# The down products of the previous block, moved between the gate and the up products of a block, in a decoder step on 8 cores

## The chip, the cores and the metric

One Trainium2 chip, all 8 of its cores. Every core runs the same program on its own 128 tokens and its own decode sequence, and no core waits for another. The metric is the device time of the slowest core in microseconds, here the median of several executions.

## What is computed

One layer of a decoder trunk: RMSNorm, one combined input projection, an mLSTM head group and a pooling group, an output projection with residual, then RMSNorm, a SwiGLU FFN with residual, and a final RMSNorm. The change lies in the FFN and what follows it:

```
x = x + jnp.einsum('btc,cd->btd', mix, w_out).astype(x.dtype)
h2 = rmsnorm(x, g_ffn)
a = jnp.einsum('btd,df->btf', h2, w_gate)
bu = jnp.einsum('btd,df->btf', h2, w_up)
x = x + jnp.einsum('btf,fd->btd', jax.nn.silu(a) * bu, w_down).astype(x.dtype)
...
y_prompt = rmsnorm(xp, g_final)
```

D_MODEL is 1024, the FFN is 2816 wide, everything is float32.

## The kernel before, in words

Each core has 128 prompt tokens and one decode token, 129 columns in all. The FFN's width is cut into 22 blocks of 128 (`FT` = 22, f = 0 to 21). A block f has three weight chunks of 512 KB, gate, up and down, which SyncE loads in that order into 20 slots. A slot is filled again when the work on the chunk in it is done (`chunk_used`): for gate and up that is the last product that reads it, for down it is the decode token's step `acc_s`.

**TensorE.** Gate and up of a block are 8 float32 products each of 128x129 (`plain`, line 1183; each shows as two matmul records). They go into two neighbouring PSUM banks of three pairs taken in turn (`GU_BANK`). The products of down are split into a high and a low part of both operands: `down(f)` (from line 1428, products on line 1441) has three terms, `hid_hi` by `wd_hi`, `hid_hi` by `wd_lo` and `hid_lo` by `wd_hi`, each into two halves of the output, so 6 products of 128x512. They add into the two banks from `Y_BANK` over all blocks. Before its first product `down(f)` waits for `hid_split` (f + 1), which VectorE raises when `hid_lo(f)` is written, and for `wd_split` (f + 1).

**ScalarE and VectorE.** For block f from 3 on, ScalarE makes `sig` from gate's bank as soon as gate is done (line 760). VectorE makes `prod` = gate x sig (line 1139), then waits for up and makes `hid` (line 1146). ScalarE copies its high part, `hid_hi` (764), VectorE subtracts to get `hid_lo` (1152). Then ScalarE makes `wd_hi` of block f + 1 (743), VectorE `wd_lo` of block f + 1 (1108), and after it the decode token's product with down's rows, `acc_s` (line 1119, in block 0 line 1116), one instruction for each block. Both engines do their work strictly in this order. `acc_s` runs late in the first blocks, as a table says: in the round of f = 5 VectorE does two of them, and in that of f = 7 again two; from f = 8 on each round does its own.

```
SAMPLE_IN = {0: (), 1: (), 2: (0,), 3: (1,), 4: (2,), 5: (3, 4), 6: (5,), 7: (6, 7)}
```

**The order on TensorE.** It is the order in which the loop is written. Up to f = 1 there are gate and up alone. At f = 2 come gate(2), up(2), down(0), down(1). From f = 3 to 20 a block is gate(f), up(f), down(f-1). After up(21) come the residual of the decode token (line 1454) and of the prompt (1450, 8 products of 128x128 by the identity), down(20), the first half of the decode token's column sums (`sample_sums`, line 1459, which wait for all 22 `acc_s` by `s_prod`), down(21), and the second half of the sums. The final norm follows on ScalarE and VectorE (lines 771 to 784).

Of the kernel before, what the change touches and what calls it, by code (L numbers as in the profile page):

```python
# [33 lines left out]
FT = 2816 // P  # L34
# [75 lines left out]
def trunk_program():  # L110
# [176 lines left out]
    with ExitStack() as ctx:  # L287
# [5 lines left out]
        for stage, names in STEPS.items():  # L293
            counter, value = sem(stage), 0
            for name in names.split():
                name, _, times = name.partition("*")
                ev[name] = counter
                step_value[name] = [value + i + 1 for i in range(int(times or 1))]
                value = step_value[name][-1]

        def at(name, nth=0):

            return ev[name], step_value[name][nth - 1]
# [53 lines left out]
        def chunk_in(j):  # L357

            return ring_in[slot(j)], 16 * fill(j)
# [23 lines left out]
        def weights(j):  # L383

            return raw_chunk(j).rearrange("p (k n) -> p k n", n=P)
# [26 lines left out]
        DOWN_FIRST = 2  # L412
# [765 lines left out]
        def _(pe):  # L1178
            def plain(out, j, mov, ks, begin=True, end=True):

                w = weights(j)
                for i, k in enumerate(ks):
                    ins = pe.matmul(out, w[:, i, :], mov(k), start=begin and i == 0, stop=end and i == len(ks) - 1)  # L1183
                return ins
# [234 lines left out]
            def sum_of_squares(total, made, added):  # L1419

                pe.wait_ge(added, KT - 2)
                pe.matmul(ps[:, 6, 0:N], ones[:], total[:], start=True, stop=False)
                pe.wait_ge(made, KT)
                return pe.matmul(ps[:, 6, 0:N], ones[:], sq2[:, KT - 1, :], start=False, stop=True)
# [3 lines left out]
            def down(f):  # L1428

                pe.wait_ge(hid_split, f + 1)  # L1430
                pe.wait_ge(wd_split, f + 1)
                if f == 0:
                    pe.wait_ge(*at("ffn_std"))
                terms = ((hid_hi, wd_hi), (hid_hi, wd_lo), (hid_lo, wd_hi))
                if f == FT - 1:
                    order = [(t, i) for i in range(2) for t in terms]
                else:
                    order = [(t, i) for t in terms for i in range(2)]
                for (h, w), i in order:
                    first, last = f == 0 and (h, w) == terms[0], f == FT - 1 and (h, w) == terms[-1]  # L1440
                    ins = pe.matmul(ps[:, Y_BANK + i, :], h[:, f % 3, :], w[:, f % 3, i * W:(i + 1) * W], start=first, stop=last)  # L1441
                    if last:
                        ins.then_inc(half_done, 1)
                if f < FT - 1:
                    ins.then_inc(down_done, 1)

            def residual():

                for n in range(KT):
                    pe.matmul(ps[:, Y_BANK + n // H, n % H * P:(n % H + 1) * P], own(n)[:, CHUNK], ident, start=False, stop=False)  # L1450
# [11 lines left out]
            for f in range(FT):  # L1462
                x_in = xn2n if f >= RAW_FROM else xn2
                for up in range(2):
                    j = J_GU + FFN_CHUNKS * f + up
                    pe.wait_ge(*chunk_in(j))
                    if up == 0:
                        if f >= 3:
                            pe.wait_ge(hid_done, f - 2)
                        elif f:  # L1470
                            pe.wait_ge(resid, KT)
                        if f == RAW_FROM:
                            pe.wait_ge(*at("x_normed"))
                    if f == 0 and up == 0:
                        pe.wait_ge(x_gained, KT - 1)
                        plain(ps[:, GU_BANK[0], 0:N], j, lambda k: xn2[:, k, :], range(KT - 1), end=False)
                        pe.wait_ge(x_gained, KT)
                        pe.matmul(ps[:, GU_BANK[0], 0:N], weights(j)[:, KT - 1, :], xn2[:, KT - 1, :], start=False, stop=True)\
                          .then_inc(gate_done, 1)
                        continue  # L1480
                    plain(ps[:, GU_BANK[f % 3] + up, 0:N], j, lambda k: x_in[:, k, :], range(KT))\
                        .then_inc(gu_done if up else gate_done, 1)
                    if f == 0:
                        sum_of_squares(x_total, x_sq, x_added).then_inc(ev["ffn_ssq"], 1)
                if f == DOWN_FIRST:
                    down(0)
                if f >= DOWN_FIRST and f < FT - 1:
                    down(f - 1)
            pe.wait_ge(hid_done, FT - 2)
            sample_residual()  # L1490
            residual()
            down(FT - 2)
            pe.wait_ge(s_prod, FT)
            pe.wait_ge(hid_done, FT)
            sample_sums(range(0, S_BEFORE))
# [103 lines left out]
```

## Time and profile before

| | |
|---|---|
| median of 3 runs | 277.04 us (276.61 to 277.15) |
| the profiled execution | 276.5 us |
| its span, slowest core (core 1) | 274.9 us |
| spans of the 8 cores | 271.5 to 274.9 us |
| TensorE matmul busy, core 1 | 266.6 us, 97% |
| VectorE busy | 142.5 us, 52% |
| ScalarE busy | 89.4 us, 33% |
| granted TensorE clock, mean, core 1 | 0.990 |

The span runs from the first to the last instruction of a core; the time of the execution holds a little more, 1.6 us here. A share of busy time is a mean over the whole program. For a change in the FFN the stretch from 166 us to the end is what counts, and in it the order in time of a few instructions, so most of what is read is the timeline.

### The profile page before, as it was taken

Reading aid. Unit: us, or ns where it says so; the run is one execution under the profiler, and the core shown is the slowest. Engines: PE = TensorE matmul, PEld = TensorE weight load, DVE = VectorE, ACT = ScalarE, POOL = GpSimd, SP = SyncE. Lnnn points to the kernel's source line nnn. Section 1 sums busy time; section 2 is a strip of 40 time slices with the busy share of each in tenths; the row PEclk is TensorE's granted clock in tenths of the full one; section 3 lists DMA queues with packets and bytes.
Section 4 is the critical chain, followed back from the end, with each engine's and each line's share of the span. In section 5 each row is a group of like instructions: output and inputs, shape, how many; then the busy total and the mean of one; then the engine's idle time right before and its main releaser. Section 6 shows DMA issues by size and latency. Waiting matters only on the chain.

```text
span 274.9 us, 5460 instructions; the slowest of 8 cores (271.5 to 274.9 us)
## 1 busy us (share of the span) xinstructions
PE 266.6 (97%) x1925; PEld 249.5 (91%) x1925; DVE 142.5 (52%) x263; ACT 89.4 (33%) x174; POOL 37.7 (14%) x38
## 2 busy tenths in 40 slices
PE   7699999999999999999999999999999999999993
PEld 7599999999999879999999999999999999999993
DVE  0366417940421439142762166666775757666552
ACT  2575257130423210000323373323224242332433
POOL 2271235522000006101411200000000000000000
PEclk9799999999999999999999999999999999999998
DMA  6999667300099203999999999999999999993002
GB/s 119 276 321 319 220 224 206 99 4 0 5 297 305 82 2 115 217 310 312 327 320 319 89 134 330 343 348 342 334 317 318 337 332 343 345 337 131 1 2 77
DMA packets 19395, 60.89 MB, mean 222 GB/s; under 512 B 3620, under 2 KB 4136, under 8 KB 19368
## 3 DMA queue, kind: packets, MB, share of 16 engines
q1 hardware_dynamic: 18784, 59.48, 70.7%
q10 hardware_dynamic: 584, 1.06, 1.9%
q8 instruction: 16, 0.26, 0.4%
q14 instruction: 11, 0.09, 0.2%
HBM read 59.41 MB, written 1.12 MB: 220 GB/s over the span
## 4 chain that ended last, share of the span: by engine, by line
PE 94%; DMA 3%; ACT 1%; DVE 0%; issue 0%; ACTq 0%; DVEq 0%
PE ps L1183 37%; PE ps L1264 34%; PE ps L1441 11%; PE ps L1403 5%; DMA ring<-w_kv 3%; PE ps L1334 2%; PE ps L1450 1%; ACT xn2n L771 0%; PE ps L1192 0%; PE ps L1353 0%; PE ps L1392 0%; PE ps L1361 0%; PE ps L1341 0%; PE ps L1352 0%; PE ps L1365 0%
## 5 line engine op out<-in xcount | busy, mean ns | idle before, releaser
L1264 PE MATMUL ps<-kv_hi,xh_mov 128*128 128x512 f32 x336 | 63.7, 326 | 2.4 <-ACT kv_hi L610 2.4
L1264 PEld LDWEIGHTS ps<-kv_hi,xh_mov 128*128 128x128 f32 x336 | 53.0, 193 | 7.7 <-issue 2.8
L1183 PEld LDWEIGHTS ps<-xn2n,more 128*128 128x128 f32 x368 | 43.0, 191 | 1.0
L1183 PE MATMUL ps<-xn2n,more 128*128 128x129 f32 x368 | 43.1, 274 | 0.0
L1264 PE MATMUL ps<-kv_lo,xh_mov 128*128 128x512 f32 x168 | 35.5, 321 | 0.0
L1264 PEld LDWEIGHTS ps<-kv_lo,xh_mov 128*128 128x128 f32 x168 | 27.9, 190 | 2.4
L1183 PEld LDWEIGHTS ps<-xn2n,ring 128*128 128x128 f32 x240 | 28.0, 191 | 0.6
L1183 PE MATMUL ps<-xn2n,ring 128*128 128x129 f32 x240 | 28.1, 274 | 0.0
L764 ACT ACTIVATE hid_hi<-hid 128x128 fp32r<-128x128 f32 x22 | 6.8, 311 | 52.9 <-DVE hid L1146 48.3
L536 POOL TENSOR_TENSOR xh_mov<-xh_raw,xh_mov 128x1024 fp32r<-128x1024 f32 (+1 forms) x7 | 16.7, 2388 | 23.0 <-ACT xh_mov L617 23.0
L792 DVE SCALAR_TENSOR_TENSOR kv_lo<-ring,vecs_sb,kv_hi 128x1032 fp32r<-128x1032 f32 (+2 forms) x9 | 11.4, 1282 | 15.4 <-ACT kv_hi L610 15.4
L1108 DVE TENSOR_TENSOR wd_lo<-more,wd_hi 128x1024 fp32r<-128x1024 f32 x12 | 14.7, 1226 | 8.5 <-ACT wd_hi L743 8.5
L1108 DVE TENSOR_TENSOR wd_lo<-ring,wd_hi 128x1024 fp32r<-128x1024 f32 x10 | 12.3, 1225 | 8.2 <-ACT wd_hi L743 8.2
L1183 PE MATMUL ps<-hn,ring 128*128 128x129 f32 (+1 forms) x128 | 16.3, 283 | 0.0
L819 DVE COPY ghist<-ps 128x8 f32<-128x8 f32 x7 | 1.2, 167 | 28.6 <-PE ps L1264 28.6
L1441 PE MATMUL ps<-wd_hi,hid_hi 128*128 128x512 f32 x44 | 15.7, 433 | 0.0
L1183 PEld LDWEIGHTS ps<-hn,ring 128*128 128x128 f32 x128 | 15.4, 191 | 0.2 <-issue 0.2
L1119 DVE SCALAR_TENSOR_TENSOR acc_s<-more,hid,acc_s 128x1024 f32<-128x1024 f32 x12 | 15.3, 1279 | 0.1
L631 ACT ACTIVATE k_hist<-ps 128x512 f32<-128x512 f32 x7 | 4.2, 597 | 31.3 <-PE ps L1264 31.3
L1441 PE MATMUL ps<-wd_lo,hid_hi 128*128 128x512 f32 x44 | 13.9, 393 | 0.0
L1441 PE MATMUL ps<-wd_hi,hid_lo 128*128 128x512 f32 x44 | 13.8, 392 | 0.0
L1152 DVE TENSOR_TENSOR hid_lo<-hid,hid_hi 128x128 fp32r<-128x128 f32 x22 | 6.4, 292 | 13.0 <-ACT hid_hi L764 12.4
(259 smaller groups left out, 370.6 us busy)
## 6 DMA issues: line engine op xcount, KB each, us to landing
more<-w_gu SPq DMA_DIRECT2D x24, 512.0 KB, 15.0
ring<-w_gu SPq DMA_DIRECT2D x20, 512.0 KB, 15.2
more<-w_down SPq DMA_DIRECT2D x12, 512.0 KB, 15.9
ring<-w_down SPq DMA_DIRECT2D x10, 512.0 KB, 15.8
ring<-w_quo SPq DMA_DIRECT2D x8, 512.0 KB, 11.6
ring<-w_kv SPq DMA_DIRECT2D x7, 516.0 KB, 10.2
more<-w_out SPq DMA_DIRECT2D x7, 512.0 KB, 9.5
xh_raw<-x_hist SPq DMA_DIRECT2D x5, 512.0 KB, 6.6
```

Of the source, the lines that this page charges most:

```text
L536: pool.tensor_tensor(xh_mov[j % 3][:, 1, ks], xh_raw[:, j % 3, ks], xh_mov[j % 3][:, 0, ks].bitcast(F32), ALU.subtract).then_inc(xh_lo, 1)
L631: act.activation(k_hist[:, j], ps[:, hist_bank(j), :], ACT.Copy).then_inc(k_evac, 1)
L764: act.activation(hid_hi[:, f % 3, :], hid[:, f % 3, CHUNK], ACT.Copy).then_inc(hid_high, 1)
L792: dve.scalar_tensor_tensor(out=kv_lo[:, j, cols_], in0=raw_chunk(j)[:, cols_], scalar=vec("g_mix", j), in1=kv_hi[:, j, cols_].bitcast(F32) ...
L1108: dve.tensor_tensor(wd_lo[:, f % 3, :], raw_chunk(j_down(f)), wd_hi[:, f % 3, :].bitcast(F32), ALU.subtract)\
L1119: ins = dve.scalar_tensor_tensor(out=acc_s[:], in0=raw_chunk(j_down(f)), scalar=h_s, in1=acc_s[:], op0=ALU.mult, op1=ALU.add)
L1152: dve.tensor_tensor(hid_lo[:, f % 3, :], hid[:, f % 3, CHUNK], hid_hi[:, f % 3, :].bitcast(F32), ALU.subtract)\
L1183: ins = pe.matmul(out, w[:, i, :], mov(k), start=begin and i == 0, stop=end and i == len(ks) - 1)
L1264: ins = pe.matmul(out, tokens(j, x, k), c(w[:, k]), start=first and head, stop=last and w is kv_lo)
L1334: ins = pe.matmul(nv[:, h // 2, h % 2, :], k_hist[:, j, h * P:(h + 1) * P], v_hist[:, j, h, :], start=j == 0, stop=j == HT - 1)
L1403: ins = pe.matmul(ps[:, OUT_BANK[n], 0:N], w[:, k, :], mix[:, k, :], start=begin and k == ks[0], stop=end and k == ks[-1])
L1441: ins = pe.matmul(ps[:, Y_BANK + i, :], h[:, f % 3, :], w[:, f % 3, i * W:(i + 1) * W], start=first, stop=last)
```

## The change

Three edits in the loop over the FFN's blocks, all on TensorE. From f = 3 on, down(f-1) is issued right behind gate(f) and ahead of up(f). At f = 2 down(0) and down(1) stand behind up(2), as before. down(20), which stood behind the residual, is now issued at f = 21 ahead of up(21), so between up(21) and the sums only the residual is left.

```
                     plain(ps[:, GU_BANK[f % 3] + up, 0:N], j, lambda k: x_in[:, k, :], range(KT))\
                         .then_inc(gu_done if up else gate_done, 1)
+                    if f > DOWN_FIRST and up == 0:
+                        down(f - 1)
                     if f == 0:
                         sum_of_squares(x_total, x_sq, x_added).then_inc(ev["ffn_ssq"], 1)
                 if f == DOWN_FIRST:
                     down(0)
-                if f >= DOWN_FIRST and f < FT - 1:
-                    down(f - 1)
+                    down(1)
             pe.wait_ge(hid_done, FT - 2)
             sample_residual()
             residual()
-            down(FT - 2)
             pe.wait_ge(s_prod, FT)
             pe.wait_ge(hid_done, FT)
             sample_sums(range(0, S_BEFORE))
```

The order of the other engines is unchanged. On TensorE, the start of the steady part, f = 2 to 4, before (rows of 16 are gate and up together, the `more` in them is their weight chunk, and each three rows of line 1441 are one down):

```order
L1441 MATMUL ps<-wd_hi,hid_lo 128x512 x2
L1183 MATMUL ps<-xn2n,more_124 128x129 x16
L1441 MATMUL ps<-wd_hi,hid_hi 128x512 x2
L1441 MATMUL ps<-wd_lo,hid_hi 128x512 x2
L1441 MATMUL ps<-wd_hi,hid_lo 128x512 x2
L1183 MATMUL ps<-xn2n,more_132 128x129 x16
```

and the same place on TensorE now:

```order
L1441 MATMUL ps<-wd_hi,hid_lo 128x512 x2
L1183 MATMUL ps<-xn2n,more_124 128x129 x8
L1441 MATMUL ps<-wd_hi,hid_hi 128x512 x2
L1441 MATMUL ps<-wd_lo,hid_hi 128x512 x2
L1441 MATMUL ps<-wd_hi,hid_lo 128x512 x2
L1183 MATMUL ps<-xn2n,more_124 128x129 x8
L1183 MATMUL ps<-xn2n,more_132 128x129 x8
```

The 16 products of a block are parted: 8 of gate, the down of the block before, 8 of up, and gate of the next block follows up at once. At the end of the FFN, TensorE before:

```order
L1183 MATMUL ps<-xn2n,ring 128x129 x16
L1454 MATMUL ps<-x_own_sb,consts_sb 128x8
L1450 MATMUL ps<-consts_sb,x_own_sb 128x128 x8
L1441 MATMUL ps<-wd_hi,hid_hi 128x512 x2
L1441 MATMUL ps<-wd_lo,hid_hi 128x512 x2
L1441 MATMUL ps<-wd_hi,hid_lo 128x512 x2
L1459 MATMUL ps<-ones,acc_s 128x1 x4
L1441 MATMUL ps<-wd_hi,hid_hi 128x512
```

and the same place now:

```order
L1441 MATMUL ps<-wd_hi,hid_lo 128x512 x2
L1183 MATMUL ps<-xn2n,ring 128x129 x8
L1454 MATMUL ps<-x_own_sb,consts_sb 128x8
L1450 MATMUL ps<-consts_sb,x_own_sb 128x128 x8
L1459 MATMUL ps<-ones,acc_s 128x1 x4
L1441 MATMUL ps<-wd_hi,hid_hi 128x512
```

The down that stood between the residual (1450) and the sums (1459) has gone ahead of up(21).

## Rows read from the trace of the kernel before

**Rows 1.** The page: shares of the span in the chain that ended last, by engine.

```profile
PE 94%; DMA 3%; ACT 1%; DVE 0%; issue 0%; ACTq 0%; DVEq 0%
```

**Rows 2.** Waits, TensorE, whole span (waited for: us in total, times, longest us).

```profile
PE ps L1264 <- ACT kv_hi L610: 2.4, 2, 1.4
PE ps L1270 <- POOL half L529: 1.4, 1, 1.4
PE ps L1499 <- ACT s_out L777: 0.7, 1, 0.7
```

**Rows 3.** Timeline near f = 18 to 19 (start us, us, engine, line; in brackets idle before).

```profile
248.48 0.30 PEld L1441 LDWEIGHTS ps<-wd_hi,hid_hi 128*128 128x128 f32 x2
248.51 0.71 PE L1441 MATMUL ps<-wd_hi,hid_hi 128*128 128x512 f32 x2
248.86 0.29 DVE L1146 TENSOR_TENSOR hid<-ps,prod 128x129 f32<-128x129 f32 x1 [0.41 <-PE ps L1183]
...
249.79 0.29 DVE L1152 TENSOR_TENSOR hid_lo<-hid,hid_hi 128x128 fp32r<-128x128 f32 x1 [0.63 <-ACT hid_hi L764]
249.98 3.74 PE L1183 MATMUL ps<-xn2n,more 128*128 128x129 f32 x32
...
253.45 0.30 PEld L1441 LDWEIGHTS ps<-wd_hi,hid_hi 128*128 128x128 f32 x2
```

**Rows 4.** Timeline, f = 5 to 6, where VectorE does two `acc_s`.

```profile
184.58 0.29 DVE L1146 TENSOR_TENSOR hid<-ps,prod 128x129 f32<-128x129 f32 x1 [0.17 <-DVE prod L1139]
185.26 1.99 PEld L1183 LDWEIGHTS ps<-xn2n,more 128*128 128x128 f32 x16
187.17 1.86 PEld L1183 LDWEIGHTS ps<-xn2n,ring 128*128 128x128 f32 x16
187.60 2.67 DVE L1119 SCALAR_TENSOR_TENSOR acc_s<-more,hid,acc_s 128x1024 f32<-128x1024 f32 x2
188.96 0.30 PEld L1441 LDWEIGHTS ps<-wd_hi,hid_hi 128*128 128x128 f32 x2
190.64 0.29 DVE L1146 TENSOR_TENSOR hid<-ps,prod 128x129 f32<-128x129 f32 x1 [0.17 <-DVE prod L1139]
```

**Rows 5.** The same timeline, `hid` of f = 7 and f = 8, with the other two `acc_s` between.

```profile
195.31 0.29 DVE L1146 TENSOR_TENSOR hid<-ps,prod 128x129 f32<-128x129 f32 x1 [0.17 <-DVE prod L1139]
...
201.37 0.29 DVE L1146 TENSOR_TENSOR hid<-ps,prod 128x129 f32<-128x129 f32 x1 [0.17 <-DVE prod L1139]
```

**Rows 6.** Timeline, start of the steady part: gate(3), up(3) and `hid_lo(2)`.

```profile
170.39 3.77 PEld L1183 LDWEIGHTS ps<-xn2n,more 128*128 128x128 f32 x32
...
171.96 0.29 DVE L1152 TENSOR_TENSOR hid_lo<-hid,hid_hi 128x128 fp32r<-128x128 f32 x1 [0.51 <-ACT hid_hi L764]
```

**Rows 7.** Timeline, end of the FFN: behind up(21).

```profile
263.36 0.30 PEld L1454 LDWEIGHTS ps<-x_own_sb,consts_sb 128*128 128x128 f32 x2
...
264.87 1.28 DVE L1119 SCALAR_TENSOR_TENSOR acc_s<-ring,hid,acc_s 128x1024 f32<-128x1024 f32 x1
...
266.63 1.08 PEld L1459 LDWEIGHTS ps<-ones,acc_s 128*128 128x128 f32 x8
```

**Rows 8.** Timeline of core 0: TensorE released by VectorE.

```profile
11.20 1.29 DVE L792 SCALAR_TENSOR_TENSOR kv_lo<-ring,vecs_sb,kv_hi 128x1032 fp32r<-128x1032 f32 x1 [2.03 <-ACT kv_hi L610]
...
12.61 0.53 PEld L1264 LDWEIGHTS ps<-kv_lo,xh_mov 128*128 128x128 f32 x3 [0.30 <-issue]
```

**Rows 9.** Weight chunks issued in 174:176: issue time, and time to landing.

```profile
L460 SPq DMA_DIRECT2D ring<-w_gu x2: 328/448/569, 174.9 to 175.9; - x2
DMA to landing us min/median/max: 7.7/8.9/9.7
```

**Rows 10.** Windows (stretch: length, then busy us of PE, PEld, DVE, ACT, POOL, PEclk, DMA).

```profile
5.00:10.00 5.00, 2.73 (x14) 2.26 (x13) 0.75 (x1) 1.90 (x4) 0.72 (x1) 1.00 0.90 194
10.00:15.00 5.00, 4.88 (x22) 4.47 (x22) 2.23 (x3) 3.21 (x5) 2.85 (x3) 0.66 0.98 327
225.00:262.00 37.00, 37.00 (x287) 35.18 (x286) 24.39 (x39) 12.21 (x24) 0.00 (x0) 1.00 0.67 231
```

More of the change, by code:

```diff
@@ L1482, in _ @@
                         .then_inc(gu_done if up else gate_done, 1)
+                    if f > DOWN_FIRST and up == 0:
+                        down(f - 1)
                     if f == 0:
@@ L1486, in _ @@
                     down(0)
-                if f >= DOWN_FIRST and f < FT - 1:
-                    down(f - 1)
+                    down(1)
             pe.wait_ge(hid_done, FT - 2)
@@ L1491, in _ @@
             residual()
-            down(FT - 2)
             pe.wait_ge(s_prod, FT)
```

## The prediction

> **What bounds it now.** I read the views in this order. The chain that ended last says which engine sets the end: TensorE has 94% of it [rows 1]. The list of TensorE's waits says whether it ever stands still: three entries, none in the FFN [rows 2]: lines 1264 and 1270 are the key and value products and the warm-up at the program's start, line 1499 is the last product of all. So from 166 us on TensorE never waits, and the change, which leaves the number of products as it is, has nothing to win there. It can only make TensorE wait, if what it needs is now needed before it is there. That is read in the timeline, on one block [rows 3]. The reader is to see four distances in it, with "slot" for the start of the weight load with which the next group of products begins:
>
> - A block is 4.97 us (from the load at 248.48 to that at 253.45). Of that one down takes 1.47 (from its first product at 248.51 to the first of gate at 249.98).
> - `hid` starts 0.38 behind the slot that follows up (248.86 less 248.48). Here VectorE waited for up; the bracket names it.
> - `hid_lo` ends 1.22 behind the start of `hid` (249.79 + 0.29 less 248.86).
> - Gate behind a down takes 1.91 from load to load (185.26 to 187.17), up behind gate 1.79 (to 188.96) [rows 4].
>
> A release from VectorE to TensorE is seen on core 0 [rows 8]: `kv_lo` ends at 12.49, the load that waited for it starts at 12.61: 0.12. This is also the price of a wake-up that I use below.
>
> **Before, down had a whole block of slack.** `hid_lo(f)` had to be there behind gate and up of f + 1. VectorE used that slack: in two rounds it has two `acc_s` (2.67 for both) [rows 4]. `hid` of f = 5 started at 184.58 and that of f = 6 at 190.64, 6.06 apart; the same 6.06 stands between f = 7 and f = 8 [rows 5]. With one `acc_s` it is 4.67 (190.64 to 195.31), less than TensorE's 4.97, so VectorE caught up 0.3 per block.
>
> **The change, part by part.**
>
> *In a steady block.* down(f) now stands behind gate(f+1) alone. From the slot behind up(f) to the slot of down(f) there is gate, which here follows products of its own kind: 1.79. `hid_lo(f)` is there at 0.38 + 1.22 + 0.12 = 1.72. Slack 0.07, so no wait. Up is not a whole block ahead any more either: it ends 1.47 later in its block, so `hid` cannot start before that, and the lead that VectorE had is gone. This step costs 0 in the sum, and what hides it is gate's 1.79 alone; what would be late next, were `hid_lo` 0.1 later, is every down from 3 to 20. Its bounds: 0 from below, and from above a wake-up that takes twice the 0.12, which gives 0.05 in each of some 16 blocks, 0.8. I take 0, as the wake-up row is the same pair of engines.
>
> *f = 3.* `hid_lo(2)` ends at 172.25 [rows 6], with the wake-up 172.37. The slot of down(2) behind gate(3), whose first load is at 170.39, comes 1.91 later at 172.30. Wait 0.07.
>
> *f = 7 and f = 9.* Where VectorE does two `acc_s`, its round is 6.06 against TensorE's 4.97. Before, down(6) had all of gate(7) and up(7) ahead of it, and nothing waited. Now `hid(5)` is held by up(5), as is every `hid` with one `acc_s`. `hid(6)` follows 6.06 later, `hid_lo(6)` too, and down(6) is wanted 4.97 after down(5). Wait: 6.06 - 4.97 - 0.07 = 1.02. While TensorE waits VectorE goes on, so `hid(7)` (4.67 later) is held by up(7) again, and the round with acc_s 6 and 7 costs the same once more at f = 9: another 1.02. Behind the waiting down on TensorE stand up(f), and behind that VectorE and all later blocks, so both waits pass to the end in full. Sum so far 2.11.
>
> *The end.* Before, the slot behind up(21) was at 263.36, `acc_s(21)` ended at 266.15, and the sums' load started at 266.63, 3.27 behind the slot, without a wait [rows 7]. Now one down (1.47) stands ahead of up(21), so that slot comes 1.47 later in its own right, and `acc_s(21)` ends 2.79 behind it. The residual alone covers 3.27 - 1.47 = 1.80 of that. The sums start at 2.79 + 0.12 = 2.91 behind a slot that is 1.47 late: 4.38 against 3.27. Cost 1.11. Nothing of the final norm stands beside it, as all of it comes behind down(21). down(20) no longer covers VectorE's last `acc_s`; that is where its 1.47 went.
>
> *DMA.* The order of the loads is the same. An up chunk's slot is freed up to 1.47 later. The narrowest place in the early blocks are chunks issued at 174.9 to 175.9, which land within 9.7 [rows 9], by 185.6 at the latest. They are for f = 7 and 8, and up(7) is read from about 192.2 before (188.96 + 1.47 + 1.79) and later now: over 6 to spare. Cost 0; as an upper bound stands the longest wait that TensorE has anywhere, 1.4 [rows 2].
>
> *Groups.* The number of changes from gate or up to down, and back, is the same (down(0) and down(1) together, 19 single ones, one at the end: before 21 groups, now 21). The first product of a down takes longer to its successor than the others, but it does so as often as before. Cost 0.
>
> Sum: 0.07 + 1.02 + 1.02 + 1.11 = **+3.2 us**. Against the profiled execution that is 276.5 + 3.2 = 279.7 us, with a span of 278.1 on core 1. The median of the runs shown is 0.5 above that execution, 277.04, so the forecast for it is **280.2 us**.
>
> **A rule against the change.** In the rows the load of down's weights starts 0.03 ahead of its product (248.48 and 248.51) [rows 3], although what it waits for is long there (`hid_lo(18)` ends at 250.08, down(18) loads at 253.45). So nothing is drawn forward across this border even now, and a wait there has nothing of that kind to lose. By the rows the sum stays at 3.2; what the rule would give here is rival C.
>
> **Rivals.**
>
> *A, the sum as it stands:* 280.2.
>
> *B, a wait in every block.* The slack of 0.07 is no more than the spread of a few rows. If wake-up or `hid` comes 0.12 later than taken, each of 16 blocks waits 0.05, +0.8, the two long waits grow by 0.07 each (their slack is gone), and those at f = 3 and at the end by 0.12 each, 1.2 in all: 281.4. For it: the margin is small. Against it: both terms are of rows of this very program, and 1.72 is under 1.79 with the wake-up counted in.
>
> *C, a weight load laid bare.* Six products of 512 columns at 2.4 GHz are 1.28, a down takes 1.47 [rows 3], so 0.19 of it is loads and the like that lie bare. If each moved down laid as much bare again that would be 19 x 0.19 = 3.6, if none did 0; in the middle 0.1 each, 1.9: 282.1. Against it: the 0.03 above, and that by the sum only three of the 19 wait at all.
>
> *D, the clock.* From 5 to 10 us TensorE was busy 2.73 of 5 us, with two waits of 2.4 in all; in the next 5 us the granted clock was 0.66 [rows 10], that is some 3.4 us at 1.2 GHz and the rest at 2.4, a loss of 1.7. In the FFN it is 1.00. If a wait of 1.02 sets it off: 281.9. Against it: here each wait is 1.0 in a block of 6 in which TensorE is busy for the rest, not 2.3 in 5.
>
> *E, not slower.* Down between gate and up might run at its columns' rate. If the 0.19 of C came from what runs beside it (`wd_lo` and `acc_s` on VectorE read the same memory) and went away in the new place, 19 x 0.19 = 3.6 would come back: 276.6. The point from which it decides is 3.2 / 19 = 0.17 per down. Against it: VectorE's work beside down was of every kind as it caught up over the blocks, and the block stayed at 4.97 throughout. That the order is not what the edit says is no rival: the rows of the order show it.
>
> **Chances.** A 0.78, B 0.10, C 0.05, D 0.05, E 0.02. The range takes A with its own error (0.5 between an execution and the median, and 0.2 in each of three waits) and B: 279.3 to 281.8. C, D and E are left out. A measurement of this kernel can tell about 0.2%, 0.55 us, from no change; A to D are all beyond it. Slower by more than that 0.97; within it 0.02, faster 0.01, both out of E and its neighbours.
>
> **What would show it.** In the list of waits of the changed kernel: down (line 1441) waiting for VectorE's `hid_lo` (line 1152) with two entries of about 1.0 and one of 0.07 or none, and the sums (line 1459) waiting for `acc_s` (line 1119) with about 1.0. `hid` should wait for up in nearly all rounds and for `prod` only after a round of two `acc_s`. Blocks without such a wait should still be 4.97 apart. Wrong would be: more than five waits of down (B), a down over 1.5 long (C) or under 1.35 (E), a PEclk under 1.00 between 170 and 270 us (D), or two long waits whose sum isn't 2 us.

## The result and the profile after

The changed kernel takes 280.58 us in the median of 5 runs (279.87 to 304.92), the kernel before 277.04. The ratio is 1.0145, 95% interval 1.0121 to 1.0169: some 4.0 us slower. One disturbed run stands at the upper end; a ratio, here and below, is estimated from the undisturbed runs, and so is not quite the quotient of the two medians, which lie 3.5 apart here. In the profiled executions the spans of the cores grew from 271.5 to 274.9 us to 275.4 to 278.3 us.

The start of the program, which the change does not touch, differs from core to core and run to run by more than a microsecond. So the stretches compared below run from one fixed product to another: from the weight load for the FFN's sum of squares (`x_total`, before the change's first effect) to that of the last product of the program (`s_part`). In the changed kernel, core 1, as in the rows of before:

```profile
159.15 0.30 PEld L1422 LDWEIGHTS ps<-x_total,ones 128*128 128x128 f32 x2
...
273.65 0.30 PEld L1499 LDWEIGHTS ps<-s_part,ones 128*128 128x128 f32 x2 [0.74 <-issue]
```

That is 114.50 us; on the other cores it is 114.48 to 114.59. In the kernel before, on core 1:

```profile
160.15 0.30 PEld L1422 LDWEIGHTS ps<-x_total,ones 128*128 128x128 f32 x2
...
270.72 0.30 PEld L1499 LDWEIGHTS ps<-s_part,ones 128*128 128x128 f32 x2 [0.74 <-issue]
```

110.57 us, and 110.56 to 110.58 on all cores. So the whole loss, 3.93 us, lies in this stretch, and it can be read to some hundredths. I call its length "the stretch" from here on.

The page after, busy time by engine and the chain's shares (of core 5, the slowest), against [rows 1]:

```profile
PE 268.2 (96%) x1925; PEld 250.2 (90%) x1925; DVE 142.6 (51%) x263; ACT 89.3 (32%) x174; POOL 37.6 (14%) x38
PE 88%; issue 3%; DVE 3%; DMA 3%; ACT 2%; SPq 0%; DVEq 0%; ACTq 0%
```

TensorE had 94% of the chain and has 88%; VectorE had none and has 3%. The list of TensorE's waits on core 1 from 150 us on shows where the chain leaves TensorE, against [rows 2]:

```profile
PE ps L1441 <- DVE hid_lo L1152: 1.7, 2, 0.9
PE ps L1459 <- DVE acc_s L1119: 0.8, 1, 0.8
PE ps L1499 <- ACT s_out L777: 0.7, 1, 0.7
```

Two waits of down for `hid_lo`, one of the sums for `acc_s`; only the third was there before. This is the pattern that was forecast. The first of the two, in the timeline of core 1 (start, us, engine, line; idle before in brackets), against [rows 4]:

```profile
186.52 0.30 PEld L1441 LDWEIGHTS ps<-wd_hi,hid_hi 128*128 128x128 f32 x2
...
188.09 2.66 DVE L1119 SCALAR_TENSOR_TENSOR acc_s<-more,hid,acc_s 128x1024 f32<-128x1024 f32 x2
...
191.13 0.29 DVE L1146 TENSOR_TENSOR hid<-ps,prod 128x129 f32<-128x129 f32 x1 [0.17 <-DVE prod L1139]
...
192.05 0.29 DVE L1152 TENSOR_TENSOR hid_lo<-hid,hid_hi 128x128 fp32r<-128x128 f32 x1 [0.63 <-ACT hid_hi L764]
192.57 0.30 PEld L1441 LDWEIGHTS ps<-wd_hi,hid_hi 128*128 128x128 f32 x2 [1.02 <-issue]
192.60 0.70 PE L1441 MATMUL ps<-wd_hi,hid_hi 128*128 128x512 f32 x2 [0.86 <-DVE hid_lo L1152]
192.91 0.42 PEld L1441 LDWEIGHTS ps<-wd_lo,hid_hi 128*128 128x128 f32 x2
```

From the load of down(5) to that of down(6) are 6.05 us, where a block before took 4.97 [rows 3]. Between them VectorE does two `acc_s`. A second such block, 6.05 too, ends at 203.61.

A block without a wait in the list, that of down(20):

```profile
257.98 0.29 DVE L1152 TENSOR_TENSOR hid_lo<-hid,hid_hi 128x128 fp32r<-128x128 f32 x1 [0.63 <-ACT hid_hi L764]
258.50 0.30 PEld L1441 LDWEIGHTS ps<-wd_hi,hid_hi 128*128 128x128 f32 x2
...
262.04 0.29 DVE L1146 TENSOR_TENSOR hid<-ps,prod 128x129 f32<-128x129 f32 x1 [0.49 <-PE ps L1183]
...
262.97 0.29 DVE L1152 TENSOR_TENSOR hid_lo<-hid,hid_hi 128x128 fp32r<-128x128 f32 x1 [0.63 <-ACT hid_hi L764]
263.48 0.30 PEld L1441 LDWEIGHTS ps<-wd_hi,hid_hi 128*128 128x128 f32 x2
```

The reader is to see two things that the list of waits does not say. `hid_lo` ends at 258.27 and 263.26, and down's load comes 0.23 and 0.22 behind it. This distance is 0.22 or 0.23 in nearly all of the 19 moved downs, the two long waits included (0.26 and 0.27 in two early ones), so all of them are released by `hid_lo`. And the block is longer than before, by some 0.03. That is read over many blocks, from the loads of down(2) and down(20) now, and of down(2) and down(19) before:

```profile
171.47 0.30 PEld L1441 LDWEIGHTS ps<-wd_hi,hid_hi 128*128 128x128 f32 x2
...
263.48 0.30 PEld L1441 LDWEIGHTS ps<-wd_hi,hid_hi 128*128 128x128 f32 x2
```

```profile
174.09 0.30 PEld L1441 LDWEIGHTS ps<-wd_hi,hid_hi 128*128 128x128 f32 x2
...
258.41 0.30 PEld L1441 LDWEIGHTS ps<-wd_hi,hid_hi 128*128 128x128 f32 x2
```

Now there are 18 blocks in 92.01; without the two of 6.05, 16 take 79.91, 4.994 each. Before, 17 blocks took 84.32, 4.960 each.

The end, against [rows 7]:

```profile
264.74 1.98 PEld L1183 LDWEIGHTS ps<-xn2n,ring 128*128 128x128 f32 x16
266.65 0.30 PEld L1454 LDWEIGHTS ps<-x_own_sb,consts_sb 128*128 128x128 f32 x2
...
268.16 1.28 DVE L1119 SCALAR_TENSOR_TENSOR acc_s<-ring,hid,acc_s 128x1024 f32<-128x1024 f32 x1
269.66 0.97 PEld L1459 LDWEIGHTS ps<-ones,acc_s 128*128 128x128 f32 x8 [0.93 <-issue]
269.69 1.02 PE L1459 MATMUL ps<-ones,acc_s 128*128 128x1 f32 x8 [0.76 <-DVE acc_s L1119]
```

`acc_s(21)` ends at 269.44, 2.79 behind the slot as before, and the load follows 0.22 later. In the kernel before, down(20)'s load stood between the two of [rows 7]:

```profile
265.37 0.30 PEld L1441 LDWEIGHTS ps<-wd_hi,hid_hi 128*128 128x128 f32 x2
```

From load to load a down is 1.26 long (265.37 to 266.63, and now 263.48 to 264.74), and up behind it 1.91 (to 266.65), where up behind gate was 1.79.

VectorE's waits, on core 1 from 160 us on, say why its lead is gone: `hid` waited for up in 5 of the 19 rounds from f = 3 on and does now in 17.

```profile
DVE hid L1146 <- PE ps L1183: 8.4, 17, 1.0
DVE hid L1146 <- DVE prod L1139: 0.3, 2, 0.2
```

The clock stays at 1.00 through the waits (windows of core 1: length, busy PE, PEld, DVE, ACT, POOL, then PEclk, DMA):

```profile
190.00:205.00 15.00, 13.28 (x98) 12.22 (x97) 10.20 (x16) 4.38 (x9) 0.00 (x0) 1.00 1.01 329
265.00:272.00 7.00, 6.24 (x49) 5.86 (x48) 3.31 (x6) 2.18 (x4) 0.00 (x0) 1.00 0.00 0
```

### The profile page after: what moved, and what is told of

Same layout as the page of the kernel before. It is cut to its first block, busy times and chain, and to the rows that moved or that the text cites. A ratio compares the mean times of both kernels' runs of the same rounds, so it can differ in the third digit from the quotient of the medians.

```text
span 278.3 us, 5460 instructions; the slowest of 8 cores (275.4 to 278.3 us)
## 1 busy us (share of the span) xinstructions
PE 268.2 (96%) x1925; PEld 250.2 (90%) x1925; DVE 142.6 (51%) x263; ACT 89.3 (32%) x174; POOL 37.6 (14%) x38
## 3 DMA queue, kind: packets, MB, share of 16 engines
HBM read 59.41 MB, written 1.12 MB: 218 GB/s over the span
## 4 chain that ended last, share of the span: by engine, by line
PE 88%; issue 3%; DVE 3%; DMA 3%; ACT 2%; SPq 0%; DVEq 0%; ACTq 0%
PE ps L1264 33%; PE ps L1183 33%; PE ps L1441 10%; PE ps L1403 5%; DMA xh_raw<-x_hist 3%; PE ps L1334 2%; DVE acc_s L1119 1%; ACT wd_hi L743 1%; DVE hid L1146 1%; ACT xn2n L771 0%; ACT hid_hi L764 0%; PE ps L1459 0%; PE ps L1192 0%; PE ps L1392 0%; PE ps L1361 0%
```

## Experiments

The waits are where they were expected. What stood open was why each release took 0.22 us where the sum had 0.12, whether the two long waits are the two `acc_s` and nothing else, what the end costs by itself, and whether the three together are all. Ratios are to the kernel before, run on the same chip beside each; stretches are of core 1 unless said otherwise.

**1. The order of the waits.**

```
-                pe.wait_ge(hid_split, f + 1)
                 pe.wait_ge(wd_split, f + 1)
+                pe.wait_ge(hid_split, f + 1)
...
-            pe.wait_ge(s_prod, FT)
             pe.wait_ge(hid_done, FT)
+            pe.wait_ge(s_prod, FT)
```

> The changed kernel with the two waits ahead of each down in the other order (the weights' first, hid_lo's last), and the two ahead of the sums too. Theory W (a wait that stands behind the one that releases costs TensorE about 0.1 us more, which is why hid_lo's end to the load is 0.22 in the changed kernel and not the 0.12 of my sum): that distance falls to 0.12 to 0.17, the blocks without two acc_s from 4.99 to 4.96, and about 1.0 us goes: 0.1 each at f = 3, 7, 9 and the sums, 0.03 each in some 16 blocks; about 279.9 us, ratio to the kernel before 1.010 to 1.012. Rival F (0.22 is what this release takes, whatever the order): no change, ratio 1.014, distance 0.22.

Measured: 279.36 us against 276.07, ratio 1.0093 (1.0058 to 1.0128). The stretch is 113.58 on core 0 and 113.58 to 113.60 on six others, 0.92 less than the changed kernel's. (Core 1 had 114.09; its 0.5 more is in the one wait of down(2), where ScalarE had started `rstd`, line 749, 1.3 late.) The timeline of core 0, an ordinary block and then one with two `acc_s`:

```profile
185.48 0.29 DVE L1152 TENSOR_TENSOR hid_lo<-hid,hid_hi 128x128 fp32r<-128x128 f32 x1 [0.63 <-ACT hid_hi L764]
185.96 0.30 PEld L1441 LDWEIGHTS ps<-wd_hi,hid_hi 128*128 128x128 f32 x2
...
191.53 0.29 DVE L1152 TENSOR_TENSOR hid_lo<-hid,hid_hi 128x128 fp32r<-128x128 f32 x1 [0.63 <-ACT hid_hi L764]
191.93 0.30 PEld L1441 LDWEIGHTS ps<-wd_hi,hid_hi 128*128 128x128 f32 x2 [0.94 <-issue]
...
196.89 0.30 PEld L1441 LDWEIGHTS ps<-wd_hi,hid_hi 128*128 128x128 f32 x2
```

Where down truly waits, its load is 0.11 behind `hid_lo` (191.82 to 191.93), and the next block is 4.96 long. In an ordinary block the distance is 0.19, but there the load comes at the slot's own time and no longer waits. Theory W holds.

**2. Two more waits ahead of each down, both long satisfied.**

```
                 pe.wait_ge(wd_split, f + 1)
+                pe.wait_ge(hid_done, f + 1)
+                pe.wait_ge(wd_high, f + 1)
```

> The changed kernel with two more waits behind the two ahead of each down, both long satisfied. Theory W: each costs about 0.1 where hid_lo binds, so hid_lo's end to the load grows from 0.22 to about 0.4, each of the 19 blocks by about 0.2: +3.5 to +4 us, ratio to the kernel before 1.027. Rival F: +0, ratio 1.014. Between (0.05 a wait): +2, ratio 1.021.

Measured: 284.94 against 276.07, ratio 1.0289 (1.0249 to 1.0328), stretch 118.16. Two blocks of core 1:

```profile
183.38 0.29 DVE L1152 TENSOR_TENSOR hid_lo<-hid,hid_hi 128x128 fp32r<-128x128 f32 x1 [0.63 <-ACT hid_hi L764]
184.10 0.30 PEld L1443 LDWEIGHTS ps<-wd_hi,hid_hi 128*128 128x128 f32 x2 [0.16 <-issue]
...
188.58 0.29 DVE L1152 TENSOR_TENSOR hid_lo<-hid,hid_hi 128x128 fp32r<-128x128 f32 x1 [0.63 <-ACT hid_hi L764]
189.31 0.30 PEld L1443 LDWEIGHTS ps<-wd_hi,hid_hi 128*128 128x128 f32 x2 [0.17 <-issue]
```

The load now comes 0.44 behind `hid_lo`, and a block takes 5.21. So 0.11 with no wait behind the releasing one, 0.22 with one, 0.44 with three: 0.11 for each. Rival F falls. The Trainium skill (Advanced Engine Details and Errata, Miscellaneous Facts) puts the reading of a semaphore by a sequencer at 50 to 100 ns; the 0.11 measured here for a whole wait, which may hold more than the reading, is a little above that.

**3. The same two waits in the kernel before**, the control: there every wait of down is long satisfied when TensorE's sequencer comes to it.

> The kernel before with the same two more waits ahead of each down as in the changed kernel's copy. All of them are long satisfied here. Theory W (they cost only where they stand behind a release that binds): 0, ratio 1.000. If TensorE's sequencer pays for a wait in any case: 22 downs x 0.1 to 0.2, +2 to +4 us, ratio 1.008 to 1.016.

Measured: 276.31 against 276.55, ratio 0.9987 (0.9963 to 1.0012), and the stretch is 110.57 to the hundredth. 44 more waits cost nothing while the sequencer is ahead of the products. Only behind a release that binds do they count.

**4. One `acc_s` of each pair cut.**

```
                 h_s = hid[:, f % 3, SAMPLE:SAMPLE + 1]
+                n = 8 if f in (4, 7) else D
...
-                    ins = dve.scalar_tensor_tensor(out=acc_s[:], in0=raw_chunk(j_down(f)), scalar=h_s, in1=acc_s[:],
+                    ins = dve.scalar_tensor_tensor(out=acc_s[:, 0:n], in0=raw_chunk(j_down(f))[:, 0:n], scalar=h_s, in1=acc_s[:, 0:n],
```

> The changed kernel with two of the decode token's 22 acc_s, those of f = 4 and 7, cut from 1024 to 8 columns, so the decode token's output leaves out most of two blocks' share. Those are the second instructions of the two rounds with two. My sum: the waits of down(6) and down(8) go, 1.02 to 1.06 each, and nothing else: 2.1 us less than the changed kernel, ratio to the kernel before 1.007, the blocks f = 7 and 9 4.99 long. If the two waits came from something else, a load or the PSUM banks: still two waits of 1.0, ratio 1.014.

Measured: 278.08 against 276.07, ratio 1.0066 (1.0042 to 1.0090), stretch 112.41 on core 1 and 112.33 to 112.37 on five others: 2.1 less. Both waits of down are gone from the list, and the blocks that took 6.05 take 5.00 and 4.99. The two waits are the two `acc_s`.

Core 3 had 114.48 and core 7 112.87. What they have more lies ahead of down(2): its load is 14.35 and 12.88 from the start of the stretch, on the others 12.32 to 12.34. There ScalarE's `rstd`, on which `hid` of the first blocks hangs, starts 2.8 and 1.3 late; core 3:

```profile
162.87 0.37 ACT L749 ACTIVATE rstd<-ps,eps 128x129 f32<-128x129 f32 x1 [2.79 <-remote]
```

What held it is open. Five cores in the nine traces with moved early downs have such a delay. In the kernel before, down(2)'s load stands at 13.94, 1.6 later, so there would be room for some of it, but none of the three traces with that order has one.

**5. The two late `acc_s` moved to the end instead**, with nothing left out.

```
-        SAMPLE_IN = {0: (), 1: (), 2: (0,), 3: (1,), 4: (2,), 5: (3, 4), 6: (5,), 7: (6, 7)}
+        SAMPLE_IN = {f: (f - 2,) if f > 1 else () for f in range(FT - 1)} | {FT - 1: (FT - 3, FT - 2, FT - 1)}
```

> The changed kernel with acc_s two blocks late all through, one in each round from f = 2 to 20 and three in the last. My sum: the two long waits of down go (-2.1), and at the end two more acc_s of 1.39 each stand ahead of the sums (+2.8): +0.7 against the changed kernel, ratio to the kernel before 1.017, and the list of waits has the sums for acc_s with about 3.6. If the two waits aren't from the two acc_s, only the end grows: 1.024.

Measured: 283.63 against 276.55, ratio 1.0244 (1.0206 to 1.0282), stretch 118.60 on core 1, 4.1 more than the changed kernel where 0.7 was expected. The first half of it went as expected: no block over 5.0 up to f = 20, and the sums wait 3.5. But then the products themselves were slow. Waits, timeline and windows of core 1:

```profile
PE ps L1459 <- DVE acc_s L1119: 3.5, 1, 3.5
```

```profile
273.08 0.63 PE L1441 MATMUL ps<-wd_lo,hid_hi 128*128 128x512 f32 x1
273.08 0.33 PEld L1441 LDWEIGHTS ps<-wd_hi,hid_lo 128*128 128x128 f32 x1
273.51 0.63 PE L1441 MATMUL ps<-wd_hi,hid_lo 128*128 128x512 f32 x1
```

```profile
260.00:265.00 5.00, 4.84 (x37) 4.42 (x37) 3.15 (x5) 1.42 (x3) 0.00 (x0) 1.00 0.02 5
265.00:270.00 5.00, 2.45 (x22) 2.26 (x21) 3.67 (x6) 1.79 (x3) 0.00 (x0) 1.00 0.00 0
270.00:275.00 5.00, 4.01 (x14) 3.56 (x15) 0.73 (x1) 0.69 (x2) 0.00 (x0) 0.62 0.00 0
```

After the wait the granted clock is 0.62 in the next 5 us, and the products of 512 columns stand 0.43 apart, where at the full clock it is 0.23. That is the lower level, 1.2 GHz, for all of down(21) and of the second sums. On this core the stretch from the sums' load to the last product's is 6.4 us against 4.0 in the changed kernel, so 2.4 of the miss is the clock; on the others it is 5.4 to 6.6. Up to the sums' load the loss is 0.95 on most cores (111.45 against 110.5), near the 0.7 of the sum. 0.37 of it is in one block: down(20)'s took 5.36 on all cores, as `hid(20)` starts that much later behind up(20)'s load than elsewhere:

```profile
260.56 0.29 DVE L1146 TENSOR_TENSOR hid<-ps,prod 128x129 f32<-128x129 f32 x1 [0.87 <-PE ps L1183]
```

The products of up(20) ran without a gap, so this is a late start of VectorE's own, and why is open. Core 1 has 1.66; its 0.7 more lies ahead of down(2), where `rstd` started 1.5 late as in experiment 4. Rival D of the prediction is thus real here, for a wait of 3.5, and it did not come up for the waits of 1.0 in the changed kernel.

**6. down(20) put back** behind the residual; downs 2 to 19 stay moved.

```
-                    if f > DOWN_FIRST and up == 0:
+                    if DOWN_FIRST < f < FT - 1 and up == 0:
...
             residual()
+            down(FT - 2)
```

> The changed kernel with down(20) put back behind the residual; downs 2 to 19 stay between gate and up. My sum says that the end's wait for acc_s goes: 1.1 to 1.2 us less than the changed kernel, ratio to the kernel before 1.010. If the end costs nothing of its own (the time would come all from the blocks): 1.014.

Measured: 280.22 against 276.07, ratio 1.0124 (1.0088 to 1.0160), stretch 114.21 on core 1 and 114.12 to 114.18 on the others. Only 0.3 came back where 1.1 to 1.2 was expected, and the sums still wait, by the list of core 1:

```profile
PE ps L1459 <- DVE acc_s L1119: 0.5, 1, 0.5
```

The reason is in the rounds. With down(20) behind the residual, up(21) ends only 3.5 after up(20), but VectorE's round from `hid(20)` to `hid(21)` is 4.67, so `acc_s(21)` is late by that and not by up(21). What one block in the old order earns is 4.99 less 4.67, 0.32.

**7. down(20) moved by itself** in the kernel before, in which VectorE comes to the end with its lead.

```
                         .then_inc(gu_done if up else gate_done, 1)
+                    if f == FT - 1 and up == 0:
+                        down(f - 1)
...
             residual()
-            down(FT - 2)
```

> The kernel before with down(20) alone moved between gate(21) and up(21). My sum for the end by itself: +1.1 to +1.2 us, ratio to the kernel before 1.004; the sums (line 1459) wait for acc_s, no down waits over 0.1. If the end's cost needs the late rounds of the changed kernel: +0, ratio 1.000.

Measured: 277.38 against 276.55, ratio 1.0017 (0.9995 to 1.0040), which cannot be told from no change. The stretch can: 111.62 on core 1 and 111.60 to 111.62 on all, 1.05 more. The sums wait 0.8 for `acc_s`, and at their load the loss is 1.14. So the cost of moving down(20) is what the sum had, but it can't be had back by moving it back alone.

**8. All three causes out at once:** waits swapped (1), `acc_s` of f = 4 and 7 cut (4), down(20) back (6).

> The changed kernel with all three of its costs taken out: waits swapped, down(20) back behind the residual, the acc_s of f = 4 and 7 cut to 8 columns (the decode token's output leaves that out). downs 2 to 19 stay between gate and up. If the three are all there is: as the kernel before, ratio 0.999 to 1.002, and no wait of TensorE in the FFN over 0.1. If a cost of the place itself remains (a load laid bare, neighbours): above 1.002, or under 0.998 if the place helps.

Measured: 277.28 against 276.55, ratio 1.0027 (1.0001 to 1.0054), stretch 111.29. That is past the 1.002 that was set as the bound, though not clear of it. No wait of down is left, the blocks are 4.95 to 4.97 long, but the sums wait 0.4, which was not expected. The remainder, 0.7, would then be the end's, as in 6.

**9. The last four blocks in the old order**, f = 18 to 21, to test that.

```
-                    if f > DOWN_FIRST and up == 0:
+                    if DOWN_FIRST < f < FT - 4 and up == 0:
                         down(f - 1)
...
                     down(1)
+                if FT - 4 <= f < FT - 1:
+                    down(f - 1)
...
             residual()
+            down(FT - 2)
```

> The changed kernel with its last four blocks, f = 18 to 21, in the order of the kernel before (down(17) to down(20) behind up). With down(20) alone put back 0.33 us came back in the trace instead of 1.1. Theory L (what the end costs is VectorE's lead: with down behind up its round of 4.67 is shorter than TensorE's 4.96, so each last block in the old order earns about 0.3, until acc_s(21) is no longer late): four blocks earn 1.2 to 1.3, the sums no longer wait for acc_s, ratio to the kernel before 1.010. Rival P (putting down(20) back is all there is to earn at the end): 0.3 to 0.4, the sums wait about 0.5 as with down(20) alone, ratio 1.013.

Measured: 279.84 against 276.37, ratio 1.0122 (1.0089 to 1.0155), stretch 113.40: 1.10 less than the changed kernel, and the sums no longer wait. By the time alone this could not be told from rival P; the stretch and the list of waits decide for theory L.

**10. The same with the waits swapped and the two `acc_s` cut.**

> The same last four blocks in the old order, the waits ahead of down and of the sums swapped, and the acc_s of f = 4 and 7 cut to 8 columns (left out of the decode token's output). downs 2 to 16 stay between gate and up. With theory L and the other two causes all three costs are gone: from the FFN's sum-of-squares product to the last product within 0.1 to 0.2 us of the kernel before (110.6), ratio 0.998 to 1.002. If a cost of the place itself remains: 0.5 us or more above.

Measured: 276.68 against 276.37, ratio 1.0008 (0.9982 to 1.0033). The last product's load, core 1:

```profile
157.89 0.30 PEld L1423 LDWEIGHTS ps<-x_total,ones 128*128 128x128 f32 x2
...
268.53 0.30 PEld L1503 LDWEIGHTS ps<-s_part,ones 128*128 128x128 f32 x2 [0.75 <-issue]
```

The stretch is 110.64, on the other cores 110.60 to 110.63, against 110.57. Fifteen downs, 2 to 16, still stand between gate and up and cost 0.05 together. So the place itself costs TensorE at most these 0.05; the rest of the loss is made of the three causes. None of the ten was faster than the kernel before beyond its interval, and where no down waits there is nothing to earn.

## Why the prediction was right, and where it missed

The time (280.58 against 280.2) and the sign were right, and so was the mechanism in the main: TensorE, which never stood still in the FFN, now waits for VectorE at the places that were named. That the time came within 0.4 is in part luck: the sum had 3.2, the trace has 3.9, and the two medians happen to lie 3.5 apart. The terms, against what the trace of the changed kernel shows:

| term | forecast | measured |
|---|---|---|
| steady blocks, 16 | 0 | 0.55 (4.994 less 4.960 each) |
| f = 3 | 0.07 | 0.16 (load 2.07 behind gate(3)'s, slot at 1.91) |
| f = 7, f = 9 | 1.02 each | 1.09 each (6.05 less 4.96) |
| the end, at the sums' load | 1.11 | 1.12 (slot 1.38 later, load 3.01 behind it, was 3.27) |
| the end, behind it | 0 | -0.10 (3.99 less 4.09) |
| sum | 3.2 | 3.9, of 3.93 in the stretch |

- **The steady block is the step that failed.** It was priced at nothing, on a slack of 0.07 that was there with a wake-up of 0.12. The wake-up is 0.22 to 0.23. Then `hid_lo` is at TensorE at 0.38 + 1.22 + 0.23 = 1.83 behind the slot, gate's 1.79 is over, and every moved down is released late by some 0.03. That is rival B, at some 0.7 over the sum as against its 1.2; the sum stood in the way of seeing it as the likelier case.
- **Why the wake-up was mis-sized:** the row it came from [rows 8] has one wait ahead of the load. Down has two, and `hid_lo`'s stands first. Experiments 1, 2 and 3 show that the second costs 0.11 more, and only behind a release.
- **The two long waits** were right in place, number and cause (experiment 4), each 0.07 too small, which is the slack that was not there.
- **The end** came out right by two errors that cancel. The prediction moves the slot by 1.47, which is a down from product to product, but the slots are counted from load to load. There a down ahead of up adds 1.26 + 1.91 - 1.79 = 1.38. With that the sum would have been 2.91 + 1.38 - 3.27 = 1.02. The wake-up of 0.22 in place of 0.12 brings it to 1.12. (For the same reason the residual alone covers 2.01, from 263.36 to 265.37, and not 1.80.) The move of down(20) by itself costs about that, 1.14 at the sums' load (experiment 7). That its cover could be had back by down(20) alone was only my reading in experiment 6, and it fell: what covers the end is VectorE's lead of 0.3 for each block in the old order (experiments 6, 8, 9).
- **The small gain at the end** was not foreseen: before, the sums' load stood 0.23 ahead of its product, behind a wait it stands 0.03 ahead, so the product itself is nearer to its load than the sum, made from load to load, had it. From the sums' load to the last product's are 3.99 now and were 4.09. That the one makes the other was not tested.
- **Rival C**, a weight load laid bare, is out. A down is 1.46 from its first product (192.60) to the first of up (194.06), as before, and experiment 10 leaves 0.05 for 15 of them. The Trainium skill (TensorE: Matmul & The Clock Gate, Part 2) has the load pulled ahead of products in flight; here it was not at these places before either, by [rows 3]. That it is pulled ahead elsewhere, and no longer behind a wait, is what the sums' load shows (0.23 and 0.03).
- **Rival D** did not happen at waits of 1.0 and did at one of 3.5 (experiment 5). **Rival E** is out by experiment 10.
- **DMA** cost nothing, as forecast: no wait of TensorE names it in the stretch.

Left open: why the first two blocks after f = 3 took 5.04 and 5.02 on core 1, some 0.1 us of the sum. On the other cores these two have 4.97 to 4.99; four of them have a block or two of 5.03 to 5.05 elsewhere. Open too is why VectorE starts `wd_lo` 0.35 late in the round of f = 10 (idle 1.01 before it, else 0.66), in the kernel before as in the changed one: its round there is 5.02 instead of 4.67, and so TensorE's block now is 5.01 or 5.02 there on every core. And open is the late `rstd` of experiment 4, which on some cores cost 0.5 to 2.1 us with down(2) in its new place.

## What to carry to other kernels

Before a group of products is moved ahead on the busiest engine, write down how far behind its producer it will then stand, in the producer's own round and not only in the consumer's. An engine that is faster per round hides its uneven rounds in a slack of one block; halve the slack, and each uneven round is paid in full. Behind a release that binds, put the wait that is satisfied last in the last place: here that alone took back 0.92 us of 3.93. And read the distance from the producer's end to the load even where the list of waits is silent, as sixteen small waits of 0.03 do not appear in it.

## What the runs showed of the hardware that was not expected

- Each wait that follows the releasing one on TensorE costs 0.11 us, though it is satisfied: `hid_lo`'s end to the load is 0.11, 0.22 and 0.44 with none, one and three behind it. While the sequencer is ahead, 44 more cost nothing (110.57 in both).
- After one wait of 3.5 us near the end the granted clock went from 1.00 to 0.62 in the next 5 us, and products of 512 columns stood 0.43 apart instead of 0.23. On that core 2.4 of the 4.1 us that the change cost in the stretch, where 0.7 was expected, are this; on the others it is 1.4 to 2.6. Waits of 1.0 in blocks of 6 left it at 1.00.
- From one fixed product to another the cores agree to 0.02 us in the kernel before, while the spans differ by 3.4. An effect of 1.05 that the time (ratio 1.0017, 0.9995 to 1.0040) could not tell from none was plain there.
